# Packed expert loop: two casts wait for their own slot, a third goes ahead of a copy, and GpSimd makes the selection matrices

## Chip, cores and metric

The kernel runs on one core of a Trainium2 chip. The metric is the device time of one execution in microseconds. Three runs of the kernel before took 1747.28, 1747.28 and 1750.83 us (median 1747.28); one more execution was profiled.

## What is computed

Two layers over 256 tokens of width 1024 in float32: layer 0 is a sparse-attention and convolution mixer with a dense SwiGLU, layer 1 a gMLP mixer with a mixture of eight SwiGLU experts of width 3584, two per token. The change is in the mixture:

```python
logits = h @ w_router
top_logit, top_e = top_k(logits, 2); top_w = softmax(top_logit)
# each expert e gets the tokens that chose it
y_e = (silu(x_e @ w_gate[e]) * (x_e @ w_up[e])) @ w_down[e]
out[token] += top_w * y_e[row of token]
```

## The kernel before

Matrix products that need more precision are made from split operands: ScalarE casts a weight unit of 128x2048 from `raw` into `w_hi` (float32r), VectorE subtracts it from `raw` into `w_lo`, and TensorE multiplies with both. `w_hi` and `w_lo` have three slots (`PARTS`), and a unit with index p uses slot p % 3.

The order of work is written out by hand for each engine, with semaphores between them. `unit_used` counts weight units that TensorE has read, `hi_done` and `lo_done` count casts and subtractions, `raw_in[p]` counts landed loads.

Eight experts are taken in turn (`Fori(0, NE)`). An expert's token count sets its kind, read from `flag`: kind 0 (at most 64 tokens) runs the function `small`, the others run `large`. In this run five experts are of kind 0, called packed here (the first, third, fourth, seventh and eighth); the second has two tiles and the fifth and sixth have one unpacked tile.

The width of 3584 goes in seven blocks of 512. A block has six weight units of 1 MB: p = 0, 1 for up, 2, 3 for gate, 4, 5 for down. SyncE loads them into a ring of twelve slots, two blocks deep; a load waits until the unit twelve back has been used. In a packed expert the down weights are not split: TensorE reads them from `raw` in float32 (`small_down`, L1992). So a packed block splits only p = 0 to 3.

On TensorE the loop of a packed expert has, for block b: the two up units, the transposes of the block before (`h_transpose`, L2001), the two gate units, and the down run of the block before. Matmuls of split units are L1947 to L1950. ScalarE has, per block: copies of half the up and gate sums out of PSUM (L806, L811), the cast of the next block's p = 0, the SiLU (L816), the casts of p = 1 and p = 2, `small_tail` (L821: the copy of the transposed h, for which the down run waits), and the cast of p = 3. VectorE adds the halves (L1387, L1391), multiplies (L1396), and makes w_lo (L938). Each cast waits in `moe_hi` (L528 to L531) for its load and for `unit_used` to reach the third unit before it.

For each expert two matrices select its tokens: `selr` gathers rows on TensorE (L1905), and `sel01` is transposed (`pt_transpose`, L2009) into the matrix that adds the results back (L1928, and VectorE's L1377). VectorE makes them (`select`, L1317 to L1337) by comparing a row of numbers, `iota`, with each token's place in the expert. For the next expert it does so in the present one's first block, after `pt_transpose`; where the next expert has one tile, only the first 128 columns are made, in four ops (L1323). GpSimd makes constants early on, one of four convolution channels in layer 0 (L475 to L483), and the power -0.5 of each norm (L461); in the experts it has nothing to do.

Of the kernel before, what the change touches and what calls it, by code (L numbers as in the profile page):

```python
# [8 lines left out]
ALU = mybir.AluOpType  # L9
# [3 lines left out]
P = 128  # L13
T = 2
# [78 lines left out]
def program(nc, x, norm_mix_pre, norm_mix_post, norm_ffn_pre, norm_ffn_post, nsa_conv_w_in, cmp_pe,  # L93
# [4 lines left out]
    with ctx:  # L98
# [91 lines left out]
        htf = ge[:, 0, 1, 0:4 * HALF]  # L190
        router = area[:, 8192:8256]
        acc = xn

        def x_tile(part, i, c):

# [233 lines left out]
        def _(pool):  # L429
# [33 lines left out]
            def powers(c):  # L463
                for t in range(T):
                    power(c + t, 1)
# [44 lines left out]
                            base=0, pattern=[[1, P]], channel_multiplier=-1).then_inc(route_consts, 1)  # L510
            powers(6)
            powers(2)
            powers(6)


        @block.scalar
        def _(act):
# [7 lines left out]
                    act.wait_ge(unit_used, k - PARTS + 1 + 9 * it)  # L525
                a.activation(w_hi[:, k % PARTS, :], raw[:, raw_slot(k), :], ACT.Copy).then_inc(hi_done, 1)  # L526

            def moe_hi(e, b, p, n=1):  # L528
                act.wait_ge(raw_in[p], moe_landed(e, p, b))
                act.wait_ge(unit_used, unit_no(e, b, p) - PARTS + 1)  # L530
                a.activation(w_hi[:, p % PARTS, :], moe_raw(e, p, b), ACT.Copy).then_inc(hi_done, n)  # L531


# [289 lines left out]
            def small(e, before):  # L823

                moe_hi(e, 0, 5, 1 + DOWNS)
                y_out(e, before)
                up_copy(e, 0, 0, 3)
                gate_copy(e, 0, 0, 5)
                moe_hi(e, 1, 0)
                silu_sum(e, 0, 0, 2)  # L830
                moe_hi(e, 1, 1)
                pt_copy(e, 1)
                moe_hi(e, 1, 2)
                small_tail(e, 0)
                moe_hi(e, 1, 3)
                with act.Fori(1, MOE_BLOCKS - 1) as b:
                    up_copy(e, b, 0, 1)
                    gate_copy(e, b, 0, 3)
                    moe_hi(e, b + 1, 0)
                    silu_sum(e, b, 0, 2)  # L840
                    moe_hi(e, b + 1, 1)
                    moe_hi(e, b + 1, 2)
                    small_tail(e, b)
                    moe_hi(e, b + 1, 3)
                b = MOE_BLOCKS - 1
                up_copy(e, b, 0, 1)
                gate_copy(e, b, 0, 3)
                silu_sum(e, b, 0, 2)
                small_tail(e, b)
# [73 lines left out]
        def _(dve):  # L923
# [330 lines left out]

            pre_norm(3)

            def small8(i):
                return rt[:, 16 * i:16 * i + 16].rearrange("p (t e) -> p t e", t=T)

            lg, eq, mk1, mk2, io8, mm, pos2, mr, pos, cnt = (small8(i) for i in range(10))  # L1260
            col = rt[:, 160:176]
            w_out = rt[:, 192:210].rearrange("p (t e) -> p t e", t=T)

# [50 lines left out]
            dve.wait_ge(routed, 1)  # L1314


            def select(e, after):  # L1317


                k = e & (NE - 1)  # L1320

                def pick(dst, t, j, n, at, m):
                    return v.tensor_scalar(dst[:, t, j:j + n], iota[:, j:j + n], at[:, t, bass.ds(k, 1)],  # L1323
                                           m[:, t, bass.ds(k, 1)], ALU.is_equal, ALU.mult)

                if not isinstance(e, int):
                    dve.wait_ge(pt_ps, e)
                for t in range(T):
                    pick(sel01, t, 0, P, pos, mm)
                with dve.If(after >= 2):  # L1330
                    for t in range(T):
                        pick(selr, t, P, P, pos, mr)
                        pick(sel01, t, P, HALF, pos, mm)
                        pick(sel01, t, P + HALF, HALF, pos2, mm)
                for t in range(T):
                    ins = pick(selr, t, 0, P, pos, mr)
                ins.then_inc(sel_done, 1)  # L1337

            def gather_lo(i, cs, packed):
                n = HALF if packed else P  # L1340
# [55 lines left out]
                v.tensor_tensor(ge[0:HALF, 1, 0, :], ge[0:HALF, 0, 0, :], ge[0:HALF, 1, 0, :],  # L1396
                                ALU.mult).then_inc(mh_ok, 1)

            def small(e, before, after):

                moe_lo(e, 0, 5, True)
                up_add(e, 0, 0)
                gate_add(e, 0, 0)
                add_before(e, before, 1, (0, 1))
                moe_lo(e, 1, 0, True)
                small_h(e, 0)
                moe_lo(e, 1, 1, True)
                add_before(e, before, 1, (2, 3))
                moe_lo(e, 1, 2, True)
                moe_lo(e, 1, 3, True)  # L1410
                with dve.If(after < NONE):
                    select(e + 1, after)
                with dve.Fori(1, MOE_BLOCKS - 1) as b:
                    up_add(e, b, 0)
                    gate_add(e, b, 0)
                    moe_lo(e, b + 1, 0, True)
                    small_h(e, b)
                    moe_lo(e, b + 1, 1, True)
                    moe_lo(e, b + 1, 2, True)
                    moe_lo(e, b + 1, 3, True)  # L1420
                b = MOE_BLOCKS - 1
                up_add(e, b, 0)
                gate_add(e, b, 0)
                small_h(e, b)
# [22 lines left out]
                    ins = v.tensor_tensor(dst, src, hi.bitcast(F32), ALU.subtract)  # L1447
                ins.then_inc(mhl_done, 1)

            def large(e, before, after, tiles):  # L1450

                nt = len(tiles)
                moe_lo(e, 0, 5)
                if tiles[-1]:
                    up_add(e, 0, nt - 1)
                h(e, 0, tiles)
                add_before(e, before, nt, (0, 1))
                moe_lo(e, 1, 0)
                moe_lo(e, 1, 1)
                hT(e, 0, tiles)  # L1460
                add_before(e, before, nt, (2, 3))
                with dve.If(after < NONE):
                    select(e + 1, after)
                with dve.Fori(1, MOE_BLOCKS) as b:
                    moe_lo(e, b, 2)
                    moe_lo(e, b, 3)
                    if tiles[-1]:
                        up_add(e, b, nt - 1)
                    moe_lo(e, b, 4)
                    moe_lo(e, b, 5)  # L1470
                    h(e, b, tiles)
                    moe_lo(e, b + 1, 0)
                    moe_lo(e, b + 1, 1)
                    hT(e, b, tiles)

            k0 = dve.value_load(flag[0:1, 1:2], min_val=0, max_val=NONE)
            select(0, k0)
            with dve.Fori(0, NE) as e:
                kind = dve.value_load(flag[0:1, bass.ds(e + 1, 1)], min_val=0, max_val=NONE)
                before = dve.value_load(flag[0:1, bass.ds(e, 1)], min_val=0, max_val=NONE)  # L1480
                after = dve.value_load(flag[0:1, bass.ds(e + 2, 1)], min_val=0, max_val=NONE)
                enter(e, kind)
                with dve.If(kind >= 2):
                    with dve.If(kind == 2):
                        large(e, before, after, KINDS[2])
                    with dve.Else():
                        large(e, before, after, KINDS[3])
                with dve.Else():
                    with dve.If(kind == 0):
                        small(e, before, after)  # L1490
                    with dve.Else():
                        large(e, before, after, KINDS[1])
            add_out(NE, comb_banks(1), range(4))
            dve.wait_ge(acc_done, 4 * NE + 4)
            post_norm(3)
# [613 lines left out]
```

## Time and profile before

| | |
|---|---|
| runs, median | 1747.28 us |
| profiled execution | 1743.89 us, span 1742.2 us |
| TensorE matmul, busy | 1549.3 us (89%) |
| VectorE, busy | 1075.1 us (62%) |
| ScalarE, busy | 860.2 us (49%) |
| GpSimd, busy | 79.6 us (5%) |
| mean granted TensorE clock | 0.956 |
| read from memory | 422.49 MB |

Times in the profile count from the start of the span. The experts fill it from about 508 us on, and the packed ones lie at about 512 to 660, 885 to 1027, 1027 to 1170, 1437 to 1578 and 1578 to 1727 us.

### The profile page before, as it was taken

Reading aid. Unit: us, or ns where it says so; the run is one execution under the profiler, and the core shown is the slowest. Engines: PE = TensorE matmul, PEld = TensorE weight load, DVE = VectorE, ACT = ScalarE, POOL = GpSimd, SP = SyncE. Lnnn points to the kernel's source line nnn. Section 1 sums busy time; section 2 is a strip of 40 time slices with the busy share of each in tenths; the row PEclk is TensorE's granted clock in tenths of the full one; section 3 lists DMA queues with packets and bytes.
Section 4 is the critical chain, followed back from the end, with each engine's and each line's share of the span. In section 5 each row is a group of like instructions: output and inputs, shape, how many; then the busy total and the mean of one; then the engine's idle time right before and its main releaser. Section 6 shows DMA issues by size and latency. Waiting matters only on the chain.

```text
span 1742.2 us, 21739 instructions
## 1 busy us (share of the span) xinstructions
PE 1549.3 (89%) x6752; PEld 1073.6 (62%) x6753; DVE 1075.1 (62%) x1026; ACT 860.2 (49%) x871; POOL 79.6 (5%) x106
## 2 busy tenths in 40 slices
PE   6977999999977888899988888889998998888886
PEld 6966778887764436677764344446886884444442
DVE  4996554455656553656666546647878877555563
ACT  4335434435345444455555545446776775545452
POOL 0760000000000000000000000000000000000000
PEclk9987999999988999899999999999999999999998
DMA  9530265553347995466669988988997998997970
GB/s 325 204 98 24 75 204 193 182 183 118 128 163 274 331 324 182 145 220 220 232 203 344 325 303 282 331 294 300 374 338 287 371 353 283 324 333 255 323 266 36
DMA packets 200644, 424.51 MB, mean 244 GB/s; under 512 B 9886, under 2 KB 46962, under 8 KB 200562
## 3 DMA queue, kind: packets, MB, share of 16 engines
q1 hardware_dynamic: 195732, 419.57, 69.0%
q10 hardware_dynamic: 4830, 4.00, 0.8%
q8 instruction: 33, 0.54, 0.1%
q14 instruction: 49, 0.40, 0.1%
HBM read 422.49 MB, written 1.05 MB: 243 GB/s over the span
## 4 chain that ended last, share of the span: by engine, by line
PE 74%; DVE 13%; ACT 7%; issue 3%; DVEq 0%; DMA 0%; ACTq 0%; POOL 0%; SPq 0%; POOLq 0%
PE ps L1992 15%; PE ps L1504 12%; PE ps L1506 12%; PE ps L1505 12%; PE ps L1947 8%; PE ps L1948 7%; DVE w_lo L938 6%; ACT w_hi L531 5%; DVE raw L1006 2%; PE ps L1905 2%; PE ps L2001 2%; PE ps L1949 1%; PE ps L1950 1%; PE ps L1928 1%; DVE w_lo L932 1%
## 5 line engine op out<-in xcount | busy, mean ns | idle before, releaser
L938 DVE TENSOR_TENSOR w_lo<-raw,w_hi 128x2048 fp32r<-128x2048 f32 x266 | 606.4, 2290 | 297.2 <-ACT w_hi L531 290.2
L531 ACT ACTIVATE w_hi<-raw 128x2048 fp32r x266 | 509.3, 1915 | 190.2 <-PE ps L1992 73.3
L1947 PE MATMUL ps<-w_hi,ra 128*128 128x512 f32 x588 | 250.6, 426 | 104.9 <-DVE w_lo L938 95.8
L1504 PE MATMUL ps<-w_hi,ra 128*128 128x512 f32 (+2 forms) x704 | 273.6, 389 | 13.5 <-DVE w_lo L938 5.1
L1505 PE MATMUL ps<-w_lo,ra 128*128 128x512 f32 (+2 forms) x704 | 268.1, 381 | 0.0
L1506 PE MATMUL ps<-w_hi,ra 128*128 128x512 f32 (+2 forms) x704 | 268.0, 381 | 0.0
L1992 PE MATMUL ps<-raw 128*64 x560 | 258.6, 616 | 0.9 <-ACT raw L821 0.9
L1948 PE MATMUL ps<-w_lo,ra 128*64 128x512 f32 x588 | 241.7, 411 | 0.0
L1947 PEld LDWEIGHTS ps<-w_hi,ra 128*128 128x128 f32 x588 | 114.5, 195 | 203.2 <-DVE w_lo L938 127.2
L932 DVE TENSOR_TENSOR w_lo<-raw,w_hi 128x2048 fp32r<-128x2048 f32 x62 | 142.7, 2306 | 93.3 <-ACT w_hi L526 93.0
L1992 PEld LDWEIGHTS ps<-raw 128*64 128x64 f32 x560 | 76.8, 143 | 167.9 <-issue 167.4
L1504 PEld LDWEIGHTS ps<-w_hi,ra 128*128 128x128 f32 (+1 forms) x704 | 130.5, 185 | 47.2 <-DVE w_lo L938 10.6
L526 ACT ACTIVATE w_hi<-raw 128x2048 fp32r<-128x2048 f32 x62 | 118.5, 1917 | 73.3 <-PE ps L1506 68.2
L1506 PEld LDWEIGHTS ps<-w_hi,ra 128*128 128x128 f32 (+1 forms) x704 | 130.2, 185 | 26.4
L1505 PEld LDWEIGHTS ps<-w_lo,ra 128*128 128x128 f32 (+1 forms) x704 | 130.7, 186 | 24.2
L811 ACT ACTIVATE raw<-ps 64x512 f32<-64x512 f32 x42 | 24.9, 593 | 173.4 <-PE ps L1950 173.4
L1504 PE MATMUL ps<-w_hi,ht 128*128 128x512 f32 x256 | 100.1, 391 | 1.5 <-DVE ht L1184 1.5
L1505 PE MATMUL ps<-w_lo,ht 128*128 128x512 f32 x256 | 99.7, 389 | 0.0
L1506 PE MATMUL ps<-w_hi,ht 128*128 128x512 f32 x256 | 99.7, 389 | 0.0
L1948 PEld LDWEIGHTS ps<-w_lo,ra 128*64 128x64 f32 x588 | 82.4, 140 | 22.5
L1391 DVE TENSOR_TENSOR raw<-ps,raw 64x512 f32<-64x512 f32 x42 | 28.7, 683 | 95.8 <-ACT raw L811 95.8
L461 POOL TENSOR_TENSOR st<-st,neg_half 128x1 f32<-128x1 f32 x20 | 11.0, 550 | 1593.4 <-DVE st L943 1593.4
(261 smaller groups left out, 1555.1 us busy)
## 6 DMA issues: line engine op xcount, KB each, us to landing
raw<-in_moe_w_up SPq DMA_DIRECT2D x112, 1024.0 KB, 5.5
raw<-in_moe_w_gate SPq DMA_DIRECT2D x112, 1024.0 KB, 5.6
raw<-in_moe_w_down SPq DMA_DIRECT2D x112, 1024.0 KB, 5.0
raw<-in_ffn_w_gate SPq DMA_DIRECT2D x22, 512.0 KB, 3.9
raw<-in_ffn_w_up SPq DMA_DIRECT2D x22, 512.0 KB, 4.9
raw<-in_ffn_w_down SPq DMA_DIRECT2D x11, 1024.0 KB, 4.8
raw<-in_nsa_conv_w_in SPq DMA_DIRECT2D x9, 1024.0 KB, 11.9
raw<-in_gmlp_w_in SPq DMA_DIRECT2D x8, 1024.0 KB, 5.0
```

The source lines that it names most:

```text
L526: a.activation(w_hi[:, k % PARTS, :], raw[:, raw_slot(k), :], ACT.Copy).then_inc(hi_done, 1)
L531: a.activation(w_hi[:, p % PARTS, :], moe_raw(e, p, b), ACT.Copy).then_inc(hi_done, n)
L932: v.tensor_tensor(w_lo[:, k % PARTS, :], raw[:, raw_slot(k), :], w_hi[:, k % PARTS, :].bitcast(F32), ALU.subtract).then_inc(lo_done, 1)
L938: v.tensor_tensor(w_lo[:, p % PARTS, :], moe_raw(e, p, b), w_hi[:, p % PARTS, :].bitcast(F32), ALU.subtract).then_inc(lo_done, n)
L1006: ins = v.scalar_tensor_tensor(out=yT[:, cc, :], in0=cT[:, cc, j:j + S], scalar=w, in1=yT[:, cc, :], op0=ALU.mult, op1=ALU.add)
L1504: t_.matmul(dst, lh, rh, start=start, stop=False)
L1505: t_.matmul(dst, lh, rl, start=False, stop=False)
L1506: return t_.matmul(dst, ll, rh, start=False, stop=stop)
L1905: last = t_.matmul(ps[:, bank, o:o + P], xres[:, t, c * P:c * P + P], selr[:, t, i * P:i * P + P], start=t == 0, stop=t == 1)
L1947: t_.matmul(dst, both, rh, start=start, stop=False)
L1948: return t_.matmul(dst[0:HALF], hi, rl, start=False, stop=False)
L1992: last = t_.matmul(ps[0:HALF, q, :], htf[:, c * HALF:c * HALF + HALF], w[:, cc * D + q * 512:cc * D + q * 512 + 512], start=False, stop=st ...
```

## The change

It has two parts. In `small` on ScalarE, the casts of p = 1 and p = 2 in the loop wait for the unit six back (the last user of their own slot in a packed expert) in place of the unit three back, and the cast of p = 3 stands ahead of `small_tail`, in the loop and ahead of it.

```diff
-            def moe_hi(e, b, p, n=1):
+            def moe_hi(e, b, p, n=1, back=PARTS):
                 act.wait_ge(raw_in[p], moe_landed(e, p, b))
-                act.wait_ge(unit_used, unit_no(e, b, p) - PARTS + 1)
+                act.wait_ge(unit_used, unit_no(e, b, p) - back + 1)
...
                 moe_hi(e, 1, 2)
+                moe_hi(e, 1, 3)
                 small_tail(e, 0)
-                moe_hi(e, 1, 3)
                 with act.Fori(1, MOE_BLOCKS - 1) as b:
...
                     silu_sum(e, b, 0, 2)
-                    moe_hi(e, b + 1, 1)
-                    moe_hi(e, b + 1, 2)
+                    moe_hi(e, b + 1, 1, back=BLOCK_UNITS)
+                    moe_hi(e, b + 1, 2, back=BLOCK_UNITS)
+                    moe_hi(e, b + 1, 3)
                     small_tail(e, b)
-                    moe_hi(e, b + 1, 3)
```

The selection matrices of the first expert are still made by VectorE, now always whole; those of the other seven are made by GpSimd, always whole, each after the `pt_transpose` of the expert before. `select`, its branches and the load of the next kind leave VectorE.

```diff
+            pool.wait_ge(routed, 1)
+            for e in range(1, NE):
+                pool.wait_ge(pt_ps, e)
+                for t in range(T):
+                    at_e, mr_e, mm_e, at2_e = (a_[:, t, e:e + 1] for a_ in (pos, mr, mm, pos2))
+                    g.tensor_scalar(selr[:, t, :], iota, at_e, mr_e, ALU.is_equal, ALU.mult)
+                    g.tensor_scalar(sel01[:, t, 0:P + HALF], iota[:, 0:P + HALF], at_e, mm_e,
+                                    ALU.is_equal, ALU.mult)
+                    last = g.tensor_scalar(sel01[:, t, P + HALF:S], iota[:, P + HALF:S], at2_e, mm_e,
+                                           ALU.is_equal, ALU.mult)
+                last.then_inc(sel_done, 1)
             powers(6)
...
-                with dve.If(after < NONE):
-                    select(e + 1, after)
...
-            k0 = dve.value_load(flag[0:1, 1:2], min_val=0, max_val=NONE)
-            select(0, k0)
             with dve.Fori(0, NE) as e:
...
-                after = dve.value_load(flag[0:1, bass.ds(e + 2, 1)], min_val=0, max_val=NONE)
```

ScalarE, the packed loop, before: L531 is the cast (each with its two waits ahead of it), L821 the copy of the transposed h.

```order
L531 ACTIVATE w_hi<-raw 128x2048
L529 ISA
L530 ISA [waits raw_in2]
L531 ISA [waits unit_used]
L531 ACTIVATE w_hi<-raw 128x2048
L820 REGISTER_ALU
L821 ACTIVATE raw<-ps 128x256 [waits mhT_ps]
L529 REGISTER_ALU
L530 ISA [waits raw_in3]
L531 ISA [waits unit_used]
L531 ACTIVATE w_hi<-raw 128x2048
```

The same place in the changed kernel, where L548 is the cast and L838 the copy.

```order
L548 ACTIVATE w_hi<-raw 128x2048
L546 ISA
L547 ISA [waits raw_in2]
L548 ISA [waits unit_used]
L548 ACTIVATE w_hi<-raw 128x2048
L546 REGISTER_ALU
L547 ISA [waits raw_in3]
L548 ISA [waits unit_used]
L548 ACTIVATE w_hi<-raw 128x2048
L837 REGISTER_ALU
L838 ACTIVATE raw<-ps 128x256 [waits mhT_ps]
```

The cast of p = 3 (behind raw_in3) has moved ahead of the copy; the waits of the casts look the same, and only the count in them differs.

VectorE, the first block of an expert with one unpacked tile, before: L1377 adds the earlier expert's result, L1323 is the selection, L938 the subtraction.

```order
L1377 SCALAR_TENSOR_TENSOR xn<-ps,raw,xn 128x512 [waits comb_ps3]
L1382 UNCONDITIONAL_BRANCH
L1462 COMPARE_AND_BRANCH
L1323 REGISTER_ALU [waits pt_ps]
L1323 ISA
L1323 TENSOR_SCALAR raw<-raw 128x128
L1323 ISA
L1323 TENSOR_SCALAR raw<-raw 128x128
L1330 COMPARE_AND_BRANCH
```

And now, where L1376 is the addition and L955 the subtraction.

```order
L1376 SCALAR_TENSOR_TENSOR xn<-ps,raw,xn 128x512 [waits comb_ps3]
L1381 UNCONDITIONAL_BRANCH
L1459 UNCONDITIONAL_BRANCH
L1459 ISA
L955 ISA [waits hi_done]
L955 REGISTER_ALU
L955 ISA
L955 TENSOR_TENSOR w_lo<-raw,w_hi 128x2048
```

The subtraction follows the addition directly. On GpSimd the selections stand between the powers of the last norms (L466).

```order
L466 TENSOR_TENSOR st<-st,neg_half 128x1 [waits rs_in] x4
L524 TENSOR_SCALAR raw<-raw 128x256 [waits pt_ps,routed]
L525 TENSOR_SCALAR raw<-raw 128x192
L527 TENSOR_SCALAR raw<-raw 128x64
L524 TENSOR_SCALAR raw<-raw 128x256
L525 TENSOR_SCALAR raw<-raw 128x192
L527 TENSOR_SCALAR raw<-raw 128x64
L524 TENSOR_SCALAR raw<-raw 128x256 [waits pt_ps]
```

Six ops per expert, with one wait ahead of them; before, GpSimd had nothing there.

## Rows read from the trace of the kernel before

**Rows 1.** Waits from 620 us on: who waited for whom, us in total, times, longest.

```profile
DVE w_lo L938 <- ACT w_hi L531: 261.6, 173, 9.8
...
PE ps L1947 <- DVE w_lo L938: 79.9, 63, 2.7
...
DVE w_lo L938 <- issue: 7.0, 3, 2.5
```

**Rows 2.** Chain that ended last, one packed block: start us, us, what.

```profile
1007.83 0.45 PE ps L2001 x4
...
1008.62 1.92 ACT w_hi L531
...
1010.67 2.30 DVE w_lo L938
...
1013.02 0.50 PE ps L1947
```

**Rows 3.** Timeline of that block: start us, us, instruction, idle before it and its releaser.

```profile
998.63 0.61 ACT L816 ACTIVATE raw<-raw 64x512 f32<-64x512 f32 x1
...
1000.66 1.91 ACT L531 ACTIVATE w_hi<-raw 128x2048 fp32r x1 [1.41 <-PE ps L1992]
...
1005.61 0.39 PE L1948 MATMUL ps<-w_lo,ra 128*64 128x512 f32 x1
...
1008.49 0.50 PE L1947 MATMUL ps<-w_hi,ra 128*128 128x512 f32 x1 [0.22 <-DVE w_lo L938]
```

**Rows 4.** By stretch: us, busy PE/PEld/DVE/ACT/POOL, granted clock, DMA share, GB/s.

```profile
550.23:646.13 95.90, 82.74 (x261) 39.24 (x262) 55.15 (x35) 48.34 (x40) 0.00 (x0) 0.94 0.91 320
921.00:1015.13 94.13, 80.95 (x261) 38.52 (x262) 55.19 (x35) 48.34 (x40) 0.00 (x0) 0.96 0.94 331
1062.97:1158.66 95.69, 82.52 (x262) 39.31 (x262) 55.20 (x35) 48.35 (x40) 0.00 (x0) 0.95 0.92 324
1469.83:1566.41 96.58, 83.40 (x261) 39.80 (x262) 55.20 (x35) 48.34 (x40) 0.00 (x0) 0.94 0.92 325
1615.23:1710.65 95.42, 82.25 (x261) 39.31 (x262) 55.20 (x35) 48.34 (x40) 0.00 (x0) 0.95 0.73 257
1208.00:1292.00 84.00, 84.00 (x378) 68.50 (x377) 73.05 (x41) 62.68 (x39) 0.00 (x0) 1.00 1.01 370
...
921.00:939.18 18.18, 15.55 (x53) 7.53 (x54) 11.04 (x7) 9.67 (x8) 0.00 (x0) 1.00 0.93 332
```

**Rows 5.** Timeline of TensorE in the first blocks of the first and second packed expert.

```profile
546.76 0.49 PE L1947 MATMUL ps<-w_hi,ra 128*128 128x512 f32 x1 [2.88 <-DVE w_lo L938]
...
915.16 0.50 PE L1947 MATMUL ps<-w_hi,ra 128*128 128x512 f32 x1 [0.98 <-DVE w_lo L938]
...
918.89 0.50 PE L1947 MATMUL ps<-w_hi,ra 128*128 128x512 f32 x1 [1.62 <-DVE w_lo L938]
```

**Rows 6.** Chain in the first block of an expert with one unpacked tile.

```profile
1198.21 1.03 DVE raw L1323 x4
```

**Rows 7.** GpSimd: a group with mean ns, and one line with ns min/median/max.

```profile
L475 POOL TENSOR_SCALAR raw<-raw,vec 128x256 f32<-128x256 f32 x1 | 1.0, 1025 | 37.6 <-DVE raw L988 37.6
...
L480 POOL TENSOR_SCALAR raw<-raw x30: 924/976/3095, 52.4 to 117.8; 128x256 f32<-128x256 f32 x30
```

**Rows 8.** VectorE groups from 50 to 119 us, then from 120 to 170 us: busy, mean ns.

```profile
L1006 DVE SCALAR_TENSOR_TENSOR raw<-raw 128x256 f32<-128x256 f32 x70 | 41.4, 641 | 0.6
L932 DVE TENSOR_TENSOR w_lo<-raw,w_hi 128x2048 fp32r<-128x2048 f32 x8 | 19.2, 2406 | 1.4 <-ACT w_hi L526 1.3
...
L1006 DVE SCALAR_TENSOR_TENSOR raw<-raw 128x256 f32<-128x256 f32 x14 | 6.4, 480 | 0.2
```

**Rows 9.** Timeline of SyncE's transfers: start us, us from issue to landing.

```profile
1006.49 1.99 SPq L401 DMA_DIRECT2D raw<-in_moe_w_up  x2
...
1010.84 4.91 SPq L401 DMA_DIRECT2D raw<-in_moe_w_gate  x2
```

**Rows 10.** Timeline of VectorE at the first selection.

```profile
509.34 1.12 DVE L1323 TENSOR_SCALAR raw<-raw 128x128 f32<-128x128 f32 x4 [0.98 <-DVE flag L1313]
```

More of the change, by code:

```diff
@@ L192, in program, with small8 @@
         acc = xn
+        def small8(i):
+            return rt[:, 16 * i:16 * i + 16].rearrange("p (t e) -> p t e", t=T)
+        lg, eq, mk1, mk2, io8, mm, pos2, mr, pos, cnt = (small8(i) for i in range(10))
         def x_tile(part, i, c):
@@ L1255, in _ @@
             pre_norm(3)
-            def small8(i):
-                return rt[:, 16 * i:16 * i + 16].rearrange("p (t e) -> p t e", t=T)
-            lg, eq, mk1, mk2, io8, mm, pos2, mr, pos, cnt = (small8(i) for i in range(10))
             col = rt[:, 160:176]
@@ L1314, in _ @@
             dve.wait_ge(routed, 1)
[L1317 to L1337, printed above, removed]
+            for t in range(T):
+                v.tensor_scalar(selr[:, t, :], iota, pos[:, t, 0:1], mr[:, t, 0:1], ALU.is_equal, ALU.mult)
+                v.tensor_scalar(sel01[:, t, 0:P + HALF], iota[:, 0:P + HALF], pos[:, t, 0:1], mm[:, t, 0:1],
+                                ALU.is_equal, ALU.mult)
+                ins = v.tensor_scalar(sel01[:, t, P + HALF:S], iota[:, P + HALF:S], pos2[:, t, 0:1], mm[:, t, 0:1],
+                                      ALU.is_equal, ALU.mult)
+            ins.then_inc(sel_done, 1)
             def gather_lo(i, cs, packed):
@@ L1397, in small_h, with small @@
                                 ALU.mult).then_inc(mh_ok, 1)
-            def small(e, before, after):
+            def small(e, before):
                 moe_lo(e, 0, 5, True)
@@ L1448, in hT, with large @@
                 ins.then_inc(mhl_done, 1)
-            def large(e, before, after, tiles):
+            def large(e, before, tiles):
                 nt = len(tiles)
@@ L1461, in large @@
                 add_before(e, before, nt, (2, 3))
-                with dve.If(after < NONE):
-                    select(e + 1, after)
                 with dve.Fori(1, MOE_BLOCKS) as b:
@@ L1484, in _ @@
                     with dve.If(kind == 2):
-                        large(e, before, after, KINDS[2])
+                        large(e, before, KINDS[2])
                     with dve.Else():
-                        large(e, before, after, KINDS[3])
+                        large(e, before, KINDS[3])
                 with dve.Else():
                     with dve.If(kind == 0):
-                        small(e, before, after)
+                        small(e, before)
                     with dve.Else():
-                        large(e, before, after, KINDS[1])
+                        large(e, before, KINDS[1])
             add_out(NE, comb_banks(1), range(4))
```

## Prediction

> **What bounds the kernel now.** I read the page first: TensorE is busy 89% of the span and holds 74% of the chain that ended last, so a gain has to come out of TensorE's own waits. The list of waits over the expert part says which those are [rows 1]: the first matmul of a weight unit (L1947) waits on the subtraction that makes w_lo on VectorE (L938), 63 times and 79.9 us, and that subtraction waits on ScalarE's cast that makes w_hi (L531). No DMA appears as a releaser there.
>
> The chain over one block of a packed expert shows how such a wait comes about [rows 2]: four transposes of h, ScalarE's small copy, then the cast of 1.92 us, then the subtraction of 2.30 us, then the matmul that had waited. The timeline of that block names the units [rows 3]. A block splits four units, p = 0 to 3. The casts of p = 1 (at 1000.66) and, a down unit later, of p = 2 are released by a down matmul (L1992) and not by data; the cast of p = 3 stands in ScalarE's order behind the copy of the transposed h, although its slot of w_hi was last read by unit p = 0, whose last matmul starts at 1005.61 and ends at 1006.00. So TensorE finishes unit p = 2 at about 1010.4 and stands until 1013.02.
>
> The table by stretch gives the size [rows 4]. The first five rows are the packed experts' loops, the sixth an expert with one unpacked tile, the last a single period. I cut each loop from the start of the first down run to the start of the sixth, five periods each. The five loops take 95.90 + 94.13 + 95.69 + 96.58 + 95.42 = 477.72 us, 19.11 per period. One period at full granted clock takes 18.18; the loops have a mean granted clock of 0.94 to 0.96, so stretches at the lower level of 1.2 GHz cost 0.93 per period on average. In the unpacked expert of the sixth row TensorE is never idle and the clock stays at 1.00. I read the dips as following the 2.4 us stall, since they come in this loop and not in that one.
>
> **The change part by part.**
>
> *Casts of p = 1 and 2.* Now they wait for the unit six back, which has long been used. In the block of [rows 3] the SiLU ends at 999.24; the two casts follow at about 999.2 and 1001.2 and end by 1003.2, and their subtractions, 2.30 each in a row, by about 1005.8. Unit p = 2, which waited 0.22 at 1008.49, can start at 1008.27.
>
> *Cast of p = 3.* It now waits only for unit p = 0, done at 1006.00. I let ScalarE start at 1006.10 (0.1 for the wait; the 0.35 between transposes and cast in [rows 2] is the upper end, 0.03 the lower). From cast start to subtraction start is 2.05 and from there to the matmul 2.35 [rows 2], so unit p = 3 starts at 1010.50 and not at 1013.02: 2.52 gained. What is late next: TensorE itself would be ready at 1008.27 + 1.95 = 1010.22 (eight matmuls, 1008.49 to 1010.44), so 0.28 of waiting stays. Queued behind the cast are the transposed copy, for which the down run waits at the end of unit p = 3, and the next up copy; the cast ends at 1008.02, before the transposes that the copy needs end at 1008.28, so neither is later than before. The undisturbed period becomes 18.18 - 2.52 = 15.66.
>
> With no 2.4 us stall I expect no dips: 25 periods x (19.11 - 15.66) = 86 us. If all dips stayed it is 25 x 2.52 = 63.
>
> *First block.* There p = 1 and 2 keep their waits, and only the cast of p = 3 goes ahead of the copy. In the second packed expert the subtraction of p = 2 is itself late: unit p = 2 starts at 915.16 right behind it, so the next subtraction cannot end before 915.1 + 2.3, and unit p = 3 starts at about 917.4 and not 918.89: 1.5. I take this for four experts. In the first, unit p = 3 waits 2.88 and nothing else is late [rows 5]: 3.0 with its matmuls at full clock. Together 9 us; bounds 0 and 14 (2.88 five times).
>
> *Selection off VectorE.* In the two experts with one unpacked tile, the four picks stand in the chain between the accumulation and a subtraction for which TensorE waits, 1.03 us each time [rows 6] (the second row is of the same form): 2 us gained. In the packed experts they stand behind the last split and release nothing: 0. The first selection, still on VectorE, loses the load of a flag, inside the 0.98 ahead of the picks, and grows from four picks of 128 to 1024 columns in all; 1.03 for 512 columns in four ops makes at most about 1 more [rows 10]. I take 0, bounds -1 and +1. The code that leaves VectorE's loop may move the 7.0 us of issue idle ahead of L938 (three times) either way [rows 1]; 0, bounds 7 to either side.
>
> *Selection on GpSimd.* Seven times six ops of 256, 192 and 64 columns. The nearest row is its own scaled pass with two per-partition scalars, 1.025 us for 256 [rows 7], so an estimate of 1.03 + 0.77 + 0.26 = 2.1 per token tile and 4.1 per expert; waiting for VectorE one such op stretched to 3.1, so 19 at most. They start in the first block of the expert before and are wanted five blocks later, some 80 us: hidden. Behind GpSimd's seven waits for pt_ps only the powers of the last norm are queued, due after the last expert. What is not hidden is VectorE beside them. In the convolution GpSimd ran next to VectorE throughout: there L1006 took 641 ns against 480 alone, and the subtraction 2406 ns against the 2.30 us of [rows 2] [rows 8]. Per expert I put five subtractions beside GpSimd, 5 x 0.11 = 0.6, times 7 = 4 us lost; bounds 0, and 4.1 x 7 = 29 if VectorE stood still for every GpSimd op.
>
> The last bound is what a rule of the Trainium skill gives (SBUF — State Buffer, "SBUF: two separate sides"): VectorE ops with two SBUF inputs and GpSimd ops that read SBUF share a port pair under an exclusive lock, and the loser blocks for the whole instruction. The subtraction has two SBUF inputs. By it the sum would be 1679 and not 1654; the trace agrees in that GpSimd's ops stretch to 3.1 us, but VectorE's loss of 0.11 to 0.16 per op is far under a whole GpSimd op [rows 7, 8].
>
> *DMA.* A block needs 6.29 MB. In the packed loops the queue moved 320 to 331 GB/s at a share of 0.91 to 0.94, which is 352 at a share of one; in the unpacked expert 370 [rows 4]. So a block costs the queue 17.0 to 17.9 us, more than 15.66, and it falls back 1.3 to 2.2 per block, 7 to 11 over five. It can: loads land 2 to 5 us after issue [rows 9], and are issued when the ring's slot comes free two blocks ahead, 31 us, of which about 7 go to splitting ahead of use. That leaves some 19 us of lead, which is regained where the next expert's first blocks run slowly. Cost 0; the other end is a loop that runs at 17.0 to 17.9, 34 to 56 us dearer.
>
> *Sum.* 86 + 9 + 2 - 4 = 93 us. The profiled execution took 1743.89 (span 1742.2), so 1651; the median of the runs shown is 1747.28, 3.4 more, and I forecast 1654.
>
> **The rivals.**
>
> *The DMA queue takes over.* For it: 15.66 is under either price of a block, and the shares are over 0.9 already. Against it: the lead, and a packed expert's 42 units at 352 GB/s take 125 us, about what the faster expert takes from one expert's first loop period to the next one's (142 to 145 by the starts in [rows 4], less 5 x 3.45 and 1.5). If it bites in every period, 1654 + 34 to 56 = 1688 to 1710.
>
> *The clock still dips.* The remaining 0.28 wait, or the small down matmuls, keep the dips: 1654 + 23 = 1677. For it: the cause of the dips is read from a comparison of loops only. Against it: clock 1.00 in the loop without stall, and 18.18-us periods that had the stall and no dip.
>
> *GpSimd shuts VectorE out.* GpSimd's selection falls in the one block where every subtraction is late. If VectorE stood still for every op at its own length, 4.1 per expert, the time is 1679; if for all six at the stretched 3.1 us, 19 per expert and 130 over seven, it is 1747 - 97 + 130 = 1780, slower than before. Slower begins at 14 us lost per expert. Against it: 0.11 to 0.16 per op in the convolution.
>
> *The casts come no earlier* because they really wait for their data: 1747 less 2. Against it: their releaser in the trace is TensorE.
>
> **How the numbers follow.** Forecast 0.71 (own range 1641 to 1668: GpSimd from 0 to 12, first blocks 0 to 14, issue idle), DMA 0.12, clock 0.08, GpSimd at 1679 0.03 and slower than before 0.03, no earlier 0.03. From 1641 to 1690 holds nine tenths of the forecast, the clock case, the milder GpSimd case and the near edge of DMA, about 0.8. A difference of 0.2% is about the least that can be told from no change. Faster takes the first four and half of the last: 0.95; same 0.02, slower 0.03.
>
> **What would show it.** In the loops, periods of 15.5 to 16, a granted clock near 1.00 and waits of L1947 on L938 of 0.3 us; casts of p = 1 and 2 without idle time behind the SiLU; the DMA share near 1.0; six GpSimd ops in each expert's first block, and subtractions there of at most 2.8 us. Wrong: casts waiting for DMA, periods at 17 or more, clock at 0.95, or subtractions of 3 us and more beside GpSimd.

## The result, and the profile after

| | before | after |
|---|---|---|
| runs, median (lowest to highest) | 1747.28 us (1743.18 to 1750.83) | 1634.95 us (1632.39 to 1636.10) |
| profiled execution, span | 1742.2 us | 1634.2 us |

The ratio is 0.9356, with a 95% interval from 0.9332 to 0.9380: 112.3 us less, against a forecast of 93 (1654 us, range 1641 to 1690). The time lies below the range. The direction and the large term were right. Some 12 to 17 us came from a place that the sum had at nothing, VectorE's code, and the 4 us charged for GpSimd did not fall due.

First what answers to [rows 4]: the table by stretch of the changed kernel, again from the first to the sixth down run of each packed expert's loop, five periods (the columns are those of [rows 4]).

```profile
566.49:644.01 77.52, 75.93 (x293) 39.71 (x292) 47.54 (x34) 42.64 (x40) 0.00 (x0) 1.00 1.04 393
905.05:983.53 78.48, 76.39 (x261) 37.48 (x260) 54.28 (x35) 47.61 (x40) 2.09 (x3) 1.00 1.04 385
1026.27:1104.71 78.44, 76.43 (x262) 37.49 (x261) 54.27 (x35) 47.60 (x40) 2.09 (x3) 1.00 1.02 382
1403.23:1481.69 78.46, 76.43 (x261) 37.48 (x260) 54.28 (x35) 47.60 (x40) 2.10 (x3) 1.00 1.02 385
1524.42:1602.85 78.43, 76.41 (x261) 37.48 (x261) 54.28 (x35) 47.60 (x40) 0.00 (x0) 1.00 0.85 320
```

(The first row is cut one period late and ends with a shorter last one.) Five periods take 78.45, which is 15.69 each where 15.66 was forecast, and the granted clock is 1.00 in every loop where it was 0.94 to 0.96. So the loops gave 25 x (19.11 - 15.69) = 85.5 us (five loops of five periods).

The chain through one block says that the next thing late is what the forecast named: TensorE, then the cast of p = 3 behind the matmuls of p = 0, its subtraction, and the matmul that waits for it.

```profile
1033.35 0.43 PE ps L1939
...
1035.51 1.92 ACT w_hi L548
...
1037.56 2.30 DVE w_lo L955
...
1039.91 0.50 PE ps L1939
```

L1939 is the old L1947, L548 the cast, L955 the subtraction. The matmul at 1039.91 had waited 0.39. The waits of this kind in the changed kernel, from 500 us on, come to 26.2 us in 40, against 95.8 in 72 before; counted from 620 us on, as in [rows 1], they come to 19.3 in 34 against 79.9 in 63:

```profile
PE ps L1939 <- DVE w_lo L955: 26.2, 40, 4.5
```

What is left of the 112 us lies outside the loops, most of it where an expert is entered. It shows in two places of the page. One is the list of DMA queues: an instruction queue, through which an engine's code is loaded, carried 49 packets before and carries 13 after (columns: packets, MB, share of 16 engines). It is VectorE's: in e4 below, a shorter program of VectorE alone takes it from 49 to 13. Before:

```profile
q14 instruction: 49, 0.40, 0.1%
```

After:

```profile
q14 instruction: 13, 0.11, 0.0%
```

The other is VectorE at an expert's first subtractions. Before, at the entry of the seventh expert (the timeline of ScalarE and VectorE, start us, us, instruction, idle before it):

```profile
1432.51 1.91 ACT L531 ACTIVATE w_hi<-raw 128x2048 fp32r x1 [1.47 <-issue]
...
1431.80 0.68 DVE L1447 TENSOR_TENSOR ht<-ps,ht 128x512 fp32r<-128x512 f32 x1
1439.03 2.29 DVE L938 TENSOR_TENSOR w_lo<-raw,w_hi 128x2048 fp32r<-128x2048 f32 x1 [6.55 <-ACT w_hi L531]
```

After, at the same place:

```profile
1371.81 1.91 ACT L548 ACTIVATE w_hi<-raw 128x2048 fp32r x1 [1.47 <-issue]
...
1373.96 2.29 DVE L955 TENSOR_TENSOR w_lo<-raw,w_hi 128x2048 fp32r<-128x2048 f32 x1 [2.18 <-ACT w_hi L548]
```

Before, the cast ended at 1434.42, and the subtraction, which waits for nothing else that the profile shows, began at 1439.03, 4.6 later; after, it begins 0.24 behind the cast's end. So the cast, which the row names, is not what ended the wait. In the stretch from 1428 to 1441 the instruction queue moved two packets, at 1434.70 and 1437.44, both inside that wait:

```profile
q14 instruction: 2, 0.02, 0.3%
```

That gives the theory the experiments test, theory A in the expectations: VectorE's loop over the experts, with the selection in it, was long enough that its code was loaded again in every turn, and VectorE stood while it was; without the selection it stays loaded. The rivals: the earlier casts on ScalarE ended these stalls (theory B), or it is the instructions that ran (the flag's load, the branches, the selection's ops, called picks, with a column from a register) and not the length of the program (rival C).

### The profile page after: what moved, and what is told of

It reads as the page before. It is cut to its first block, busy times and chain, and to the rows that moved or that the text cites. A ratio compares the mean times of both kernels' runs of the same rounds, so it can differ in the third digit from the quotient of the medians.

```text
span 1634.2 us, 21668 instructions
## 1 busy us (share of the span) xinstructions
PE 1518.4 (93%) x6752; PEld 1066.4 (65%) x6753; DVE 1062.5 (65%) x994; ACT 856.8 (52%) x871; POOL 176.4 (11%) x148
## 4 chain that ended last, share of the span: by engine, by line
PE 75%; DVE 14%; ACT 6%; issue 3%; DMA 1%; POOL 0%; DVEq 0%; SPq 0%; ACTq 0%; POOLq 0%
PE ps L1984 15%; PE ps L1496 13%; PE ps L1498 13%; PE ps L1497 13%; PE ps L1939 7%; DVE w_lo L955 6%; PE ps L1940 6%; ACT w_hi L548 4%; DVE raw L1023 2%; PE ps L1897 2%; DVE w_lo L949 1%; PE ps L1719 1%; PE ps L1993 1%; PE ps L1920 1%; PE ps L1942 1%
## 5 line engine op out<-in xcount | busy, mean ns | idle before, releaser
L955 DVE TENSOR_TENSOR w_lo<-raw,w_hi 128x2048 fp32r<-128x2048 f32 x266 | 603.4, 2287 | 211.0 <-ACT w_hi L548 210.9
L548 ACT ACTIVATE w_hi<-raw 128x2048 fp32r x266 | 506.0, 1912 | 185.9 <-PE ps L1940 119.6
L1939 PE MATMUL ps<-w_hi,ra 128*128 128x512 f32 x588 | 245.0, 417 | 34.4 <-DVE w_lo L955 26.2
L1984 PE MATMUL ps<-raw 128*64 x560 | 247.8, 595 | 0.9 <-ACT raw L838 0.9
L1940 PE MATMUL ps<-w_lo,ra 128*64 128x512 f32 x588 | 235.0, 400 | 0.0
L1939 PEld LDWEIGHTS ps<-w_hi,ra 128*128 128x128 f32 x588 | 112.8, 192 | 126.1 <-DVE w_lo L955 49.8
L1498 PEld LDWEIGHTS ps<-w_hi,ra 128*128 128x128 f32 (+1 forms) x704 | 130.6, 186 | 26.6
L524 POOL TENSOR_SCALAR raw<-raw 128x256 f32<-128x256 f32 x14 | 41.6, 2974 | 811.0 <-PE ps L2001 811.0
```

The lines of the kernel that those rows point to most:

```text
L524: g.tensor_scalar(selr[:, t, :], iota, at_e, mr_e, ALU.is_equal, ALU.mult)
L955: v.tensor_tensor(w_lo[:, p % PARTS, :], moe_raw(e, p, b), w_hi[:, p % PARTS, :].bitcast(F32), ALU.subtract).then_inc(lo_done, n)
L1498: return t_.matmul(dst, ll, rh, start=False, stop=stop)
L1939: t_.matmul(dst, both, rh, start=start, stop=False)
L1940: return t_.matmul(dst[0:HALF], hi, rl, start=False, stop=False)
L1984: last = t_.matmul(ps[0:HALF, q, :], htf[:, c * HALF:c * HALF + HALF], w[:, cc * D + q * 512:cc * D + q * 512 + 512], start=False, stop=st ...
```

## The experiments

The table has every kernel's median and its ratio to the kernel before run beside it, the packets of VectorE's instruction queue, the mean period of the five packed loops, and three stretches read from the timelines: from the last down run of a packed expert to the first one in the next packed expert's loop, A from the third expert to the fourth, B from the fourth over two unpacked experts to the seventh, C from the seventh to the eighth.

| kernel | us | ratio, 95% | packets | period | A | B | C |
|---|---|---|---|---|---|---|---|
| before | 1747.28 | | 49 | 19.11 | 36.67 | 300.00 | 36.97 |
| after | 1634.95 | 0.9356 (0.9332 to 0.9380) | 13 | 15.69 | 31.56 | 287.35 | 31.55 |
| e1_acts_only | 1649.87 | 0.9434 (0.9414 to 0.9454) | 50 | 15.70 | 35.10 | 298.61 | 33.84 |
| e2_pool_only | 1728.29 | 0.9882 (0.9860 to 0.9903) | 13 | 19.05 | 33.09 | 288.85 | 33.08 |
| e3_dead_code | 1647.04 | 0.9421 (0.9397 to 0.9445) | 49 | 15.69 | 33.37 | 295.85 | 33.72 |
| e4_before_short | 1728.47 | 0.9890 (0.9864 to 0.9917) | 13 | 19.10 | 33.03 | 290.76 | 33.02 |
| e10_acts_short | 1635.13 | 0.9354 (0.9340 to 0.9369) | 14 | 15.69 | 31.49 | 289.27 | 31.48 |
| e5_after_short | 1632.04 | 0.9335 (0.9321 to 0.9348) | 13 | 15.69 | 31.61 | 287.27 | 31.55 |
| e8_pool_tiny | 1632.03 | 0.9325 (0.9309 to 0.9341) | 13 | 15.70 | 32.81 | 287.45 | 31.56 |
| e9_pool_triple | 1630.91 | 0.9332 (0.9317 to 0.9346) | 14 | 15.69 | 31.55 | 287.38 | 31.56 |
| e11_after_again | 1630.85 | 0.9328 (0.9310 to 0.9347) | 13 | 15.69 | 31.57 | 287.27 | 31.55 |
| e7_order_only | 1634.83 | 0.9346 (0.9328 to 0.9364) | 13 | 15.85 | 31.57 | 287.36 | 31.57 |
| e12_entry | 1624.03 | 0.9295 (0.9269 to 0.9321) | 13 | 15.69 | 30.51 | 286.21 | 30.50 |
| e13_entry_adds | 1621.09 | 0.9282 (0.9257 to 0.9307) | 13 | 15.70 | 29.20 | 284.78 | 29.22 |

**e1_acts_only**: the kernel before with the diff's ScalarE hunks and nothing else.

> The kernel before with the change on ScalarE alone: splits 2 and 3 wait for their own slot and split 4 goes ahead of the transposed copy; the selection stays on VectorE. The changed kernel beat the forecast by about 20 us, and all of it lies where an expert is entered, on VectorE. Theory A (code): VectorE's loop over experts, with the selection in it, is long enough that VectorE has to load code again at most experts' starts (49 packets of its instruction queue before, 13 after). Then this kernel keeps those stalls: 1747 - 85 (loop periods) - 8 (first blocks) = 1654, range 1648 to 1660, with about 49 packets on VectorE's instruction queue. Theory B (ScalarE): the earlier casts also end the stalls at the entries; then the time is 1635 to 1640.

Measured 1649.87 us and 50 packets: theory A. The casts alone give 97.7 us and leave the stalls. At the entry of the fourth expert the timelines of VectorE and TensorE show one whole:

```profile
1001.16 2.29 DVE L938 TENSOR_TENSOR w_lo<-raw,w_hi 128x2048 fp32r<-128x2048 f32 x1 [1.15 <-ACT w_hi L531]
1005.63 2.29 DVE L938 TENSOR_TENSOR w_lo<-raw,w_hi 128x2048 fp32r<-128x2048 f32 x1 [2.18 <-issue]
...
1007.98 0.50 PE L1947 MATMUL ps<-w_hi,ra 128*128 128x512 f32 x1 [2.35 <-DVE w_lo L938]
1008.31 0.55 PE L1948 MATMUL ps<-w_lo,ra 128*64 128x512 f32 x1
1008.67 0.63 PE L1947 MATMUL ps<-w_hi,ra 128*128 128x512 f32 x1
```

VectorE waits 2.18 for nothing that the profile shows, and one packet of its instruction queue moves at 1003.41, where that gap begins. TensorE stands 2.35 behind it, and its next matmuls take 0.63 instead of 0.39: the granted clock has fallen (0.55 from 1010 to 1012). In the changed kernel the two subtractions follow each other without a gap (1003.98, 4.49 for both), no stall there is over 0.98, and no matmul takes 0.63. A is 35.10 against 31.56. A stall of that size does not always bring the lower clock: at e1's next packed entry behind a packed expert, in C, TensorE stands 2.43 and the granted clock stays at 1.00.

**e2_pool_only**: the changed kernel with ScalarE's code of before.

> The changed kernel with ScalarE's order and waits as before: only the selection is moved to GpSimd. Theory A (code on VectorE): about 18 us gained, 1747 - 18 = 1729, range 1724 to 1734, with about 13 packets on VectorE's instruction queue and loop periods of about 19.1 as before. Theory B (ScalarE): 1747 - 2 (two selections of 1.03 out of the chain) = 1745. The forecast's own terms (selection 2 gained, 4 lost beside GpSimd) give 1749.

Measured 1728.29, in theory A's range: 19.3 us from moving the selection, with loop periods of 19.05 (19.11 before) and 13 packets. The forecast's terms for the same edit came to 2 us lost.

**e3_dead_code**: the changed kernel with the old selection as loaded code that never runs; all that VectorE executes for it is one test and branch per expert.

```diff
...
                 moe_lo(e, 1, 3, True)
+                with dve.If(kind == 3):
+                    old_select(e + 1, kind)
                 with dve.Fori(1, MOE_BLOCKS - 1) as b:
```

(and the same in `large`; `old_select` is the old function.)

> The changed kernel with the old selection put back into VectorE's loop at its old places, but under a condition that no expert of these inputs meets (kind 3), so that it is loaded code that never runs; GpSimd still makes the matrices. VectorE's program has 651 rows as against 559 in the changed kernel and 658 in the one before. Theory A (length of the code): the stalls at the experts' starts come back: 1635 + 15 to 20 = 1650 to 1655, and about 49 packets on VectorE's instruction queue. Rival C (what runs: the flag load, the branches taken and the picks with a column from a register hold VectorE up, not the length of the code): 1635 to 1637, packets about 13.

Measured 1647.04, below the expected 1650 to 1655, and 49 packets: the stalls come back with code that nothing executes, which rival C can't give. The profile puts six of its waits, one at the entry of each expert from the third on, down to no releaser:

```profile
DVE w_lo L955 <- issue: 26.6, 6, 9.0
```

The 26.6 is not the price, as parts of these waits are there in the changed kernel too: at the third expert's entry VectorE idles 8.96 here, at 868.91, and 2.51 there. A, B and C add up to 362.94 against 350.46, 12.5 us; the median is 12.1 above the first one of the changed kernel.

**e4_before_short**: the opposite, a program made shorter without touching what runs.

```diff
-                    with dve.If(kind == 2):
-                        large(e, before, after, KINDS[2])
-                    with dve.Else():
-                        large(e, before, after, KINDS[3])
+                    large(e, before, after, KINDS[2])
```

> The kernel before without VectorE's branch for experts with two unpacked tiles (kind 3), which none of these inputs' experts takes: nothing that VectorE executes for them changes except one test of a register, but its program falls from 658 rows to 582. Selection and ScalarE are as before. Theory A (length of the code): most of the 18 us are gained, 1727 to 1736, and the instruction queue's packets fall from 49 towards 13. Rival C (what runs): 1747, packets 49.

Measured 1728.47 and 13 packets, 19.1 us below the kernel before with its selection and its casts untouched. The stretch from 1028 shows the subtractions in a row that were 2.06 apart in the kernel before:

```profile
1036.85 4.49 DVE L938 TENSOR_TENSOR w_lo<-raw,w_hi 128x2048 fp32r<-128x2048 f32 x2 [1.15 <-ACT w_hi L531]
```

After these four theory A stands and both rivals have fallen. One thing they do not part: a kernel with another length also has its code in other places, and whether the length alone decides, or also where the loop begins, was not tested.

**e10_acts_short**: ScalarE's hunks of the change together with e4's edit; the selection still on VectorE.

> The kernel before with ScalarE's part of the change and without VectorE's branch for two unpacked tiles (none of these experts takes it); the selection stays on VectorE, in a program of 582 rows (790 instructions). If the length of VectorE's code is what moving the selection bought, this kernel is as fast as the changed one but for the forecast's 2 us of picks in two chains: 1637, range 1633 to 1640, about 13 packets on VectorE's instruction queue. If the selection on GpSimd is worth something of its own, it stays near 1645 to 1650.

Measured 1635.13, the changed kernel's time. In A to C the one difference from it that counts is B, 289.27 against 287.35, and B holds the two entries of experts with one unpacked tile: 1.9 us, 1.8 over all three stretches, for the forecast's 2 for the picks in the chain. Moving the selection bought 1.8 us of its own; the rest was the length of the program.

**e5_after_short**: e4's edit in the changed kernel.

> The changed kernel without VectorE's branch for two unpacked tiles: 506 rows (711 instructions) as against 559 (771). If there is a length below which the loop's code stays loaded, and the changed kernel is already below it (its instruction queue is silent after 565 us), nothing is left to gain: 1635, range 1632 to 1637, 13 packets. If every row of the loop costs (12 us for 92 rows in the kernel with the dead code), 53 rows fewer give 1628.

Measured 1632.04 with A, B and C as in the changed kernel within 0.1. Nothing left to gain: the stalls are there at 863 (e3) and 872 (before, e1) instructions of VectorE's whole program, of which the loop over the experts is a part, and gone at 790 (e4, e10), 771 (after) and 711 (e5).

**e8_pool_tiny** and **e9_pool_triple**: GpSimd's selection cut to one op of 64 columns per expert (the kernel leaves out the rest of it), and done three times.

```diff
...
-                for t in range(T):
+                for n in range(3):
+                  if n:
+                    last.then_inc(again, 1)
+                    pool.wait_ge(again, 2 * (e - 1) + n)
+                  for t in range(T):
```

> The changed kernel with one GpSimd op of 64 columns per expert in place of the six; it leaves out the rest of the selection of the experts 2 to 8, which then work on rows chosen wrongly, in the same number. The forecast charged 4 us for VectorE beside GpSimd (bounds 0 and 29): by it 1631; by its upper bound 1606. By the trace of the changed kernel, where the subtractions took 2287 ns on average as against 2290 before, nothing: 1635, range 1632 to 1637.

> The changed kernel with GpSimd's six ops per expert done three times over, some 40 us of GpSimd per expert in place of 14, all still far ahead of the gather that wants them. If VectorE loses nothing beside GpSimd: 1635, range 1633 to 1637. At the forecast's 0.11 per subtraction, some seven more subtractions beside GpSimd per expert: 7 x 7 x 0.11 = 5 more, 1640. If the subtractions stood still for GpSimd's ops: far above 1660.

Measured 1632.03 and 1630.91, the second below its expected 1633 to 1637, with GpSimd busy 100.7 and 371.7 us: more work on GpSimd did not make the kernel slower. The subtraction's group in the first, then in the second (busy us, mean ns, idle before):

```profile
L952 DVE TENSOR_TENSOR w_lo<-raw,w_hi 128x2048 fp32r<-128x2048 f32 x266 | 603.5, 2287 | 209.8 <-ACT w_hi L545 209.6
```

```profile
L960 DVE TENSOR_TENSOR w_lo<-raw,w_hi 128x2048 fp32r<-128x2048 f32 x266 | 604.3, 2290 | 206.4 <-ACT w_hi L553 206.3
```

3 ns on average, 0.8 us in all, for 271 us more of GpSimd. The 90 subtractions of e9 that lie beside an op of GpSimd took 2294 ns on average and 2442 at most. The stretch A of 32.81 in e8 stands alone and has no part in this; the same kernel's C is 31.56.

**e11_after_again**: the changed kernel once more.

> The changed kernel once more, beside the next three: 1635, range 1632 to 1637. In the two groups of experiments so far kernels that differ from it only in GpSimd's work came out 3 to 4 us below its first time; if that is variation from one execution to the next in the part ahead of the experts, this one comes out between 1631 and 1636 too, and from the first gather on it takes 1118 to 1120 as in the first profile.

Measured 1630.85, below the expected 1631 to 1636 by a hair. A, B, C and the loops repeat within 0.1; its first gather starts at 513.44 against 515.32, and the way from the first expert's last down run to the third expert's loop takes 258.49 against 261.04. With 1.15 less from the gather to the first down run they add up to 5.6 of the 5.7 between the two profiled spans (the medians differ by 4.1). From the first gather to the end it took 1115, three less than expected here, so part of the variation lies behind the gather, most of it in the third expert's entry. Differences of 4 us between groups of runs say nothing; the next three are read against this one.

**e7_order_only**: the waits of the casts of p = 1 and 2 (splits 2 and 3 in the expectation) as before.

```diff
-                    moe_hi(e, b + 1, 1, back=BLOCK_UNITS)
-                    moe_hi(e, b + 1, 2, back=BLOCK_UNITS)
+                    moe_hi(e, b + 1, 1)
+                    moe_hi(e, b + 1, 2)
```

> The changed kernel with the waits of splits 2 and 3 as before (they wait for a down run that does not use their slot); only split 4 ahead of the transposed copy, and the selection on GpSimd, are left. By the trace of the changed kernel the cast of split 3 would then run from the end of the down run, about 1033.3 to 1035.2, and the cast of split 4 waits for its slot until 1035.5 in any case: periods of 15.7, 1635, range 1632 to 1638. Rival (the free waits are what lets ScalarE keep up): the cast of split 4 comes later by one cast, periods of 17 or more, 1665 to 1680, with the clock's dips back.

Measured 1634.83, 4.0 above e11: periods of 15.85 instead of 15.69, 25 x 0.16 = 4.0. The clock stays at 1.00. Unit p = 2 has the wait of 0.22 that it had in [rows 3]:

```profile
1037.14 0.50 PE L1939 MATMUL ps<-w_hi,ra 128*128 128x512 f32 x1 [0.22 <-DVE w_lo L955]
```

So of the loops' 85 us the order of the cast of p = 3 (split 4) carries 81, and the waits add 4 on top of it.

**e12_entry** and **e13_entry_adds**: the same kind of move at the entry. The first, on ScalarE and VectorE:

```diff
                 up_copy(e, 0, 0, 3)
-                gate_copy(e, 0, 0, 5)
                 moe_hi(e, 1, 0)
+                gate_copy(e, 0, 0, 5)
...
                 up_add(e, 0, 0)
+                moe_lo(e, 1, 0, True)
                 gate_add(e, 0, 0)
                 add_before(e, before, 1, (0, 1))
-                moe_lo(e, 1, 0, True)
```

The second moves besides it `add_before(e, before, 1, (2, 3))` behind the next two `moe_lo`.

> The changed kernel with the same kind of move in a packed expert's first block: ScalarE casts the first split of block 1 ahead of the gate copy, and VectorE subtracts it ahead of the gate addition, where the trace of the changed kernel shows it idle for 2.24 us. In the third expert the down run starts at 1026.27 after waits of TensorE of 0.95, 0.69 and 0.98 on subtractions; worked out by the durations of that trace it starts at 1024.6. 1.6 for each of four experts and perhaps the first: 6 to 8 us less than the changed kernel beside it. Rival: the gate copy, 0.6 later, delays h and its transposes by as much, and nothing is gained: 0 to 2.

> The kernel with the earlier first split, and besides it VectorE's second pair of accumulations (1.39 us) of a packed expert's first block moved behind the subtractions of splits 3 and 4. If VectorE's order bounds the entry, another 1.4 for each of four experts, 5 us less than the kernel without it; if TensorE is the bound there by then, nothing; if the accumulations now delay the first block of the loop, up to 5 more.

Measured 1624.03 and 1621.09, 6.8 and 9.8 below e11; the intervals of the ratios lie just apart for e13 and overlap for e12. A, B and C became 1.06 shorter each in e12 and another 1.3 to 1.4 in e13: 3.2 and 7.2 together, the repeatable part; e13's step from e12, 2.9 in the medians and 4.0 in A to C, is short of the 5 expected. The expected 1.6 per entry was too much: the subtraction of p = 1 now waits 0.75 for its cast, which stands behind the gate copy:

```profile
1006.30 2.29 DVE L955 TENSOR_TENSOR w_lo<-raw,w_hi 128x2048 fp32r<-128x2048 f32 x1 [0.75 <-ACT w_hi L548]
```

e13 beats both kernels of this case: 1621.09, a ratio of 0.9282 (0.9257 to 0.9307).

## Why the prediction missed, step by step

**What bounds the kernel.** That TensorE's waits on the subtractions are the price held for the loops. At the entries the same waits had another cause than the row names: of the 261.6 us that [rows 1] put to VectorE waiting for L531, some were waits for code, such as most of the 6.55 at 1439.03.

**Casts of p = 1 and 2, and of p = 3.** Right: 15.69 for 15.66, the remaining wait 0.39 for 0.28, the two casts behind the SiLU without a gap. The SiLU and the two casts in the timeline of ScalarE, which answer to the first two rows of [rows 3]:

```profile
1028.81 0.61 ACT L833 ACTIVATE raw<-raw 64x512 f32<-64x512 f32 x1
1029.33 3.70 ACT L548 ACTIVATE w_hi<-raw 128x2048 fp32r x2
```

**The clock.** Right: no stall of 2.4 us in the loop, no dip, 1.00 throughout. e1's entries show the other half only in part: the lower level follows the stall of 2.35 in A and not the stall of 2.43 in C.

**First block.** Right in sum. In A, B and C the casts make 4.57 (e4 to e10) or 4.56 (e2 to after) for three packed entries, 1.52 each for 1.5; the third expert's stretch falls from 260.76 to 259.18 between e4 and e10, 1.6, which is not clear of variation (the changed kernel has 261.04 and, run again, 258.49); the first expert's way from the gather to its first down run from 38.03 to 34.38, 3.65 for 3.0. Together 9.8 for 9, or 8.2 without the third expert's.

**Selection off VectorE.** Right for the picks: 1.8 for 2.

**The code that leaves VectorE's loop.** This is the step that failed. It was put at "0, bounds 7 to either side", from the 7.0 us that [rows 1] show as issue idle. What it measured is 12.5 (dead code back in), 15.3 (e1 to e10) and 16.8 (e4 out of before) in A to C, and 19 in the medians of e4 (16.5 in the two traces, from the first gather to the end). The bound was too small for two reasons that the trace of before already held. The label "issue" marks only three of the stalls, those where the cast had ended before VectorE's previous instruction did; where VectorE was idle already, the whole wait, fetch and all, stands under the cast that had come last by the profile, as at 1439.03. And a stall of VectorE is not the whole price: TensorE's clock fell behind some of them. At the seventh expert of before its matmuls take 0.63 from 1442.82 on, at a granted clock of 0.50:

```profile
1442.23 0.79 PE L1947 MATMUL ps<-w_hi,ra 128*128 128x512 f32 x1 [2.77 <-DVE ra L1344]
1442.82 0.63 PE L1948 MATMUL ps<-w_lo,ra 128*64 128x512 f32 x1
```

That accounts for most of the spread between the three prices. By the granted clock of the traces, with one minus the granted clock taken as the share of the time lost (an estimate), the lower level cost 6.8 us in A to C of the kernel before, 5.1 in e1, 1.7 in e3, and nothing in the changed kernel, e2, e4 and e10. Without it the three prices are 10.0 (e4 out of before), 10.2 (e1 to e10) and 10.8 (dead code): about 2 for each of the five experts that A to C enter.

The row that would have told is the instruction queue's on the page, 49 packets, of which 36 move after 566 us, in e1 and e3 as well; in the changed kernel, e2, e4 and e10 none do, and in e5 and e9 one does (at 630.5 and 1024.9). The Trainium skill (Runtime: NRT & Kernel Launch, "Instruction fetch mechanics") says that a taken branch to code outside the part that is loaded makes the engine wait for a fetch; the trace agrees, with 2.18 us ahead of 1005.63 in e1. The same section of the Trainium skill also describes the store as a FIFO with purely sequential prefetch. Here the measurement adds that a short enough loop is not fetched again at all: the changed kernel runs seven experts' worth of it without one packet.

**Selection on GpSimd.** Mis-sized too, on the safe side: 4 us were charged and nothing was lost, also with the ops tripled. GpSimd's ops took 13.8 us per expert ((176.4 - 79.6) / 7) and not 4.1, inside the bound of 19:

```profile
L524 POOL TENSOR_SCALAR raw<-raw 128x256 f32<-128x256 f32 x14 | 41.6, 2974 | 811.0 <-PE ps L2001 811.0
```

The price per subtraction came from [rows 8], whose neighbours were other ops of GpSimd. Of the lock on the shared port, for which the prediction named the Trainium skill (SBUF — State Buffer, "SBUF: two separate sides"), the trace shows one side only: GpSimd's op takes 1211 ns at its shortest, where VectorE leaves room, and up to 7994 where VectorE is busy nearly throughout, while the subtractions keep their 2287 on average.

**DMA.** The cost of nothing held in the loops. The price of a block was too high: in the first four loops the queue moved 382 to 393 GB/s at shares of 1.02 to 1.04, where a share of one had been put at 352. At that rate a block's 6.29 MB still take 16.0 to 16.5 us (an estimate), more than a period, and the lead carried the difference, as predicted: from 650 us on a single cast waits for a DMA (1.70, ahead of 1114.50, behind the third row's five periods), and nothing on TensorE or VectorE does.

**The sum.** With what was measured: 85.5 for the loops, 9.8 for first blocks, 1.8 for the selection, 0 for GpSimd, 12.5 to 16.8 for the code: 109.6 to 113.9, and 112.3 came (112.8 in the two traces, from the first gather to the end). Without the code's term it is 97, 4 from the forecast's 93, and that 4 is GpSimd's. The range's lower end, 1641, fell because the code's term was bounded at 7. Of the rivals none took place: the queue did not hold the loop, the clock did not dip, GpSimd did not shut VectorE out.

A stall's length goes with the packets in it at the two places shown: two in the 4.6 at the seventh expert of before, one in the 2.18 at the fourth of e1. What stays open: why the stall at the third expert's entry, the longest in e3, leaves no price that stands out of the variation (the stretch takes 261.48 there, 261.04 and 258.49 in the changed kernel), why some stalls of TensorE bring the lower clock and others do not, and where between 790 and 863 instructions the change lies: no kernel between was tried.

## What to carry to other kernels

Read the packets of the instruction queue beside the length of an engine's loop: if packets keep coming in every turn, shortening that engine's code anywhere in the loop, also where it never runs, can be worth more than the work that is moved. Where a waiting row names a releaser, look up when the releaser ended; a gap of several microseconds behind it belongs to something else, and a stall on TensorE's path can cost the lower clock as well. In an engine's fixed order, put the piece of work whose inputs are ready ahead of the copy that still waits: that gave 81 us in the loop and some 7 more at the entries.

## What the runs showed of the hardware that was not expected

VectorE's loop over the experts either reads code again in every turn or hardly ever: 36 packets after 566 us in the programs of 863 and 872 instructions, at most one in those of 790, 771 and 711; no program between 790 and 863 was run. Code that never runs cost 12 us. GpSimd at 371.7 us busy instead of 100.7 did not slow the kernel, and the subtractions took 2290 and 2287 ns on average.
